# SyncE issues the stores of the rotated queries and keys, between its loads

### What does this kernel compute?

```
proj = x @ w_in + b_in                       # 1024 tokens, 1024 columns in
dq, dk, dv, iq, ik, iw, sq, sk, sv = split(proj)
dq, dk, iq, ik, sq, sk = rope(each)
score = sum_h iw[h] * relu(iq[h] . ik)       # indexer, causal
o_dsa = softmax attention of dq over the 256 best keys of score
o_swa = softmax attention of sq over a window of 128, with a sink per head
x = LN(alpha*x + concat(o_dsa, o_swa) @ w_o)
x = LN(alpha*x + cross_attention(x, mem))
x = LN(alpha*x + relu(x @ w_up)**2 @ w_down)
```

### Which lines change?

The four stores of each unit leave ScalarE's program and go into SyncE's, at the head of the passes for chunks 5, 6, 7, 8, 10 and 11, ahead of whatever else the pass issues. What each store waits for, and what waits for it to land, stays.

```diff
+            def store_roped(r):
+
+                _, what, hf = ROPE[r]
+                tok = slice(hf * HALF, (hf + 1) * HALF)
+                for part in range(2):
+                    for h in range(2):
+                        row = (BIAS_COLUMN[what] + h) * P
+                        if part == 0:
+                            sp.wait_ge(q_rounded, 2 * r + h + 1)
+                            src = q_hi[h][:].bitcast(F32)
+                        else:
+                            roped_split(sp, r, h)
+                            src = roped[r % 2][h][:]
+                        sp.dma_start(qk_dram[part, row:row + P, tok], src).then_inc(qk_stored[r % 2], 16)
...
             for c in range(2, C_MLP + 2):
+                for r in {5: (0, 1), 6: (2, 3), 7: (4, 5), 8: (6, 7, 8, 9), 10: (10, 11), 11: (12, 13)}.get(c, ()):
+                    store_roped(r)
                 if c == C_DQ:
...
-            def store_roped(r, part, h):
...
-                act.dma_start(qk_dram[part, row:row + P, tok], src).then_inc(qk_stored[r % 2], 16)
...
                     round_roped(r, h)
-                    store_roped(r, 0, h)
                 for n in carried[2:]:
                     rectify_scores(n)
-                if r < POOL_SPLIT:
-                    store_low(r)
-
-            def store_low(r):
-
-                for h in range(2):
-                    store_roped(r, 1, h)
...
-                    if v % 2 == 0 and r > POOL_SPLIT:
-                        store_low(r - 1)
...
-                if n == 4:
-                    store_low(len(ROPE) - 1)
```

### Where does the old version spend its time?

The page is one execution under the profiler, slowest core; times in us unless marked ns, Lnnn a source line. Parts: engine busy times, 40 slices in busy tenths (PEclk is TensorE's granted clock), DMA queues, the critical chain, the costliest instruction groups (busy, mean ns, idle before and its releaser), DMA issues.

```text
span 1490.4 us, 21072 instructions
## 1 busy us (share of the span) xinstructions
PE 1446.6 (97%) x7552; PEld 1233.3 (83%) x7552; DVE 1070.5 (72%) x2090; ACT 499.6 (34%) x1050; POOL 750.9 (50%) x583
## 2 busy tenths in 40 slices
PE   7999898999899999999999999999999999999997
PEld 7878788999899887888878788888888888888885
DVE  6678999888985335944339577776778777777757
ACT  3135688988876511222102211111111111111111
POOL 4340368677500033043430676766677767877612
PEclk9999999999999999999999999999999999999999
DMA  6446266666310043021110002020201111020202
GB/s 246 165 146 170 86 218 193 180 189 205 118 33 1 22 170 99 22 85 57 57 57 29 27 31 85 13 82 21 85 29 58 56 57 57 29 85 1 85 29 85
DMA packets 61478, 128.98 MB, mean 87 GB/s; under 512 B 6976, under 2 KB 34112, under 8 KB 53696
## 3 DMA queue, kind: packets, MB, share of 16 engines
q1 hardware_dynamic: 51008, 108.76, 22.2%
q10 hardware_dynamic: 10368, 18.88, 3.6%
HBM read 100.35 MB, written 27.26 MB: 86 GB/s over the span
## 4 chain that ended last, share of the span: by engine, by line
PE 90%; DVE 6%; POOL 2%; issue 1%; ACT 1%; DMA 0%; ACTq 0%; DVEq 0%; SPq 0%; POOLq 0%
PE banks L903 25%; PE banks L905 25%; PE banks L904 25%; PE banks L1112 4%; PE banks L960 2%; PE banks L961 2%; PE banks L1099 2%; PE banks L1121 2%; PE banks L1068 2%; POOL w_lo L814 1%; DVE score L1817 1%; PE banks L1048 1%; POOL w_hi L809 1%; DMA raw<-w_v_dram 0%; DVE h_buf L2196 0%
## 5 line engine op out<-in xcount | busy, mean ns | idle before, releaser
L809 POOL TENSOR_SCALAR w_hi<-raw 128x512 fp32r<-128x512 f32 x156 | 103.7, 692 | 407.2 <-PE banks L905 212.0
L2321 DVE TENSOR_TENSOR h_buf<-h_buf,banks 128x512 f32<-128x512 f32 x320 | 202.7, 679 | 13.1 <-PE banks L905 9.7
L814 POOL TENSOR_TENSOR w_lo<-raw,w_hi 128x512 fp32r<-128x512 f32 x156 | 206.9, 1358 | 0.0
L903 PE MATMUL banks<-act_hi,w_hi 128*128 128x512 f32 x512 | 199.9, 390 | 1.7 <-DVE act_lo L2175 1.7
L905 PE MATMUL banks<-act_hi,w_lo 128*128 128x512 f32 x512 | 199.9, 390 | 0.0
L904 PE MATMUL banks<-act_lo,w_hi 128*128 128x512 f32 x512 | 199.8, 390 | 0.0
L903 PE MATMUL banks<-seven_hi,hid_hi 128*128 128x512 f32 x392 | 152.6, 389 | 0.0
L904 PE MATMUL banks<-seven_lo,hid_hi 128*128 128x512 f32 x392 | 152.5, 389 | 0.0
L905 PE MATMUL banks<-seven_hi,hid_lo 128*128 128x512 f32 x392 | 152.5, 389 | 0.0
L903 PE MATMUL banks<-w_hi,act_hi 128*128 128x512 f32 x384 | 152.1, 396 | 0.0
L905 PE MATMUL banks<-w_hi,act_lo 128*128 128x512 f32 x384 | 149.8, 390 | 0.0
(11 more groups left out here) (221 smaller groups left out, 3481.6 us busy)
## 6 DMA issues: line engine op xcount, KB each, us to landing
raw<-w_down_dram SPq DMA_DIRECT2D x16, 1024.0 KB, 4.8
raw_up<-w_up_dram SPq DMA_DIRECT2D x14, 1024.0 KB, 4.8
q_tile<-qk_dram SPq DMA_DIRECT2D x176, 64.0 KB, 2.6
qk_dram<-q_hi ACTq DMA_DIRECT2D x28, 256.0 KB, 2.1
qk_dram<-roped ACTq DMA_DIRECT2D x28, 256.0 KB, 2.5
x_raw<-x_t_dram SPq DMA_DIRECT2D x8, 512.0 KB, 8.7
raw<-wk_mem_dram SPq DMA_DIRECT2D x4, 1024.0 KB, 5.3
raw<-wv_mem_dram SPq DMA_DIRECT2D x4, 1024.0 KB, 5.7
```

The costliest lines, as they stand in the source:

```text
L809: pool.tensor_scalar(w_hi[s][:, col], source[:, col], 1.0, 1.0, ALU.mult, ALU.mult)\
L814: pool.tensor_tensor(w_lo[s][:, col], source[:, col], w_hi[s][:, col].bitcast(F32), ALU.subtract).then_inc(w_ready, 1)
L903: pe.matmul(dst, lh, rh, start=(first and n == 0), stop=False)
L2321: ins = dve.tensor_tensor(out, out, ring_m[g % 6][:], ALU.add if way > 0 else ALU.subtract)
```

### What were the times without the change?

| | before |
|---|---|
| time, median of 3 runs | 1495.01 us (1494.51 to 1497.05) |
| profiled execution: time, span | 1492.25 us, 1490.4 us |
| busy over the span: PE, DVE, POOL, ACT | 97%, 72%, 50%, 34% |
| chain that ended last: PE, DVE, POOL, ACT | 90%, 6%, 2%, 1% |
| stores of `q_hi` by ScalarE: count, size, issue to landing | 28, 256 KB, 2.1 us |
| stores of `roped` by ScalarE: count, size, issue to landing | 28, 256 KB, 2.5 us |
| 60 to 90 us: PE, DVE, ACT busy | 28.94, 16.63, 3.13 us |
| 180 to 210 us: PE, DVE, ACT busy | 29.21, 28.66, 26.23 us |
| 210 to 240 us: PE, DVE, ACT busy | 27.92, 28.48, 25.25 us |
| 240 to 270 us: PE, DVE, ACT busy | 27.23, 27.41, 27.48 us |

### What happened to the run time?

Slower: a run takes 0.82% more time than it did.

| | before | after |
|---|---|---|
| time, median of 6 runs | 1494.47 us (1491.95 to 1497.05) | 1508.06 us (1501.04 to 1509.09) |
| ratio, 95% interval | | 1.0082 (1.0067 to 1.0098) |
| profiled execution: time, span | 1492.25, 1490.4 us | 1501.04, 1499.2 us |
| mean granted clock of the profiled execution | 0.996 | 0.992 |

The change costs 13.6 us in the medians. The execution that was profiled is the quickest of the six: its span is 8.8 us longer than before. The other five have clocks of 0.989 and 0.990 and no trace.

What follows compares the result with a forecast made beforehand. The prediction took TensorE to bound the stretch where the stores are issued, with VectorE close behind. Its terms, 2.6 + 3.5 - 1 = 5 us of loss, gave 1500 us, range 1494 to 1506 us.

Steps and rivals of the forecast that it cites:

- Direction and places: Slower by over 0.2% at chance 0.67, through added waits at index-key loads behind unit 3's stores and at unit 10's stores.
- First term: At the first indexer matmul: query loads begin near 86 us, behind the key loads, so TensorE loses about 2.6 us more.
- Second term: Unit 10's stores land late behind two loads; ScalarE stalls 7 to 10 us, 3.5 us reaching TensorE and GpSimd's weight split.
- Third term: On ScalarE, 56 issues taken away, credited with about 1 us because ScalarE is 1% of the chain that ended last.
- The strongest way to the other side: Stores overtake loads, landing in about 2 us; less loaded ScalarE answers VectorE's counts sooner: 1491.5 us, no separate chance given.

### Why was the prediction too low?

**The main cause.** The four stores of unit 10 (the 11th of 14 units of queries and keys) went behind two 1 MB weight loads in SyncE's order. With those four moved ahead of the two loads, and all else as in the change, the time fell from 1508.06 to 1497.15 us (ratio to before 1.0082 and 1.0012); with these four alone moved to SyncE in the kernel before, it rose from 1495.84 to 1503.10 us.

**Direction and places: right.** The prediction named two places where SyncE's fixed order makes TensorE wait: index-key loads that now stand behind unit 3's stores, and unit 10's stores behind two weight loads. With both mended, and all 56 stores still on SyncE, the kernel took 1494.50 us, ratio 0.9995 (0.9981 to 1.0009). A third loss of 0.9 to 1.0 us, between 153 and 193 us, shows in every trace with all stores on SyncE; its cause is open.

**First term, 2.6 us for query loads behind the key loads: right place and about the right size, in part by luck.** The key loads took 3.7 us to issue and not 4.8, and the query loads began at 83.97 us and not near 86. The gap ahead of the first indexer matmul grew by 2.1 us, from 1.06 to 3.19 us; the place costs 3.1 us in the trace, and beside the rest stands a lower clock (0.77 and 0.80 behind the gap) that the prediction did not count. Mending it brought 1497.15 down to 1494.50 us, 2.65 us, with intervals that overlap.

**Second term, 3.5 us (2.5 to 5) of a 7 to 10 us stall of ScalarE: the step that failed.** The stall had the forecast size: unit 10's stores took 8.3 to 10.2 us to land and ScalarE stood 9.72 us. The share of it that reaches TensorE and the weight split, half or less, was put down without a row behind it, and it was too small: the weight split behind the place came 8.8 us late in the trace, and 8.1 us were left three weight chunks further on.

- *How far the stall passes through.* The prediction let VectorE's next rotation and the score counts follow late, but not one behind the other. In ScalarE's order the counts come behind the stalled rounding, and in VectorE's order the settling of these counts comes ahead of the rotation. VectorE stood 7.1 us for them, and TensorE, which needs the bank that the rotation frees, 5.9 us.
- *What an idle TensorE does next.* The prediction had no term for it. The clock fell to 0.50 behind the gap and 11 matmuls ran per 4 us instead of 18. With 26 unused matmuls put into the gap the clock stayed at 1.00, and the split behind the place came 6.2 instead of 8.8 us late; three chunks further on it was 7.5 instead of 8.1 us, as TensorE then waited for VectorE and ScalarE. So in the trace the stall itself is most of the price and the clock 0.6 us of what lasts. The time fell from 1508.06 to 1505.06 us, with intervals that overlap, so what the clock costs in the end stays open. The Trainium skill says in "TensorE: Matmul & The Clock Gate", section "Part 1: The HAM clock gate", that the array's half rate is the default and that activity releases it; the trace agrees, 0.50 behind 5.91 us of idleness.

**Third term, 1 us back from ScalarE's 56 fewer issues: not shown.** With both places mended the ratio is 0.9995 (0.9981 to 1.0009), an interval that holds a gain of 1 us as well as none; in the trace of that kernel the way from GpSimd's split at 85.63 us to the one at 255.92 us took 170.3 us, 0.9 us longer than before. The Trainium skill says in "DMA: Bandwidth & Descriptors", section "Issuing engines are not separate DMA queues", that spreading issues over engines saves only the issuing sequencer's time; here that was 56 issues of about 0.33 us each on ScalarE, and no run shows that taking them away shortened the kernel.

**The strongest way to the other side, stores that land in about 2 us.** It did not come at unit 10. It did come for most of the others: over all 56 stores the medians on SyncE were 2.1 and 2.5 us, as on ScalarE. So a median landing time says little; the stores that somebody waited for were the exception.

**What stays open.** From GpSimd's split near 86 us to the one near 268 us the traces differ by 12.1 us: 3.1 us at the first place, 1.0 us between 155 and 193 us, 8.1 us at the second. The medians differ by 13.6 us, while the two spans of the traces differ by only 8.8 us. The five untraced runs took 1505.2 to 1509.1 us at clocks of 0.989 and 0.990, so more of each ran at the lower clock; in which stretches isn't shown.

### What carries over to other kernels?

Moving a DMA to another engine's program moves it to a place in that program's order: price each one that something waits for by the transfers issued just ahead of it there, not by the issue time saved. Follow a late landing through every engine's order up to the bottleneck, since a wait in front of unrelated work (the counts here) carries the stall further than the data does. A gap on TensorE can cost more than its length, as the clock fell behind both gaps here; but read the price some way further on too, since the engine that was waited for may still be late when the clock is full again (2.6 us of clock, of which 0.6 us were left).

### What was not expected of the hardware?

- The landing time hangs on how closely a store follows the loads, and another queue did not help. Right behind the two 1 MB loads, on the same queue, unit 10's stores took 8.3 to 10.2 us; ahead of them 2.2 to 3.5 us. Before, unit 11's stores on ScalarE's queue were issued from 207.6 us on, 1.6 us and more behind the second of these loads on SyncE's, and landed in 5.2 to 7.3 us. With both places mended they are on SyncE's own queue, issued from 3.0 us behind the same load on, and land in 5.7 to 6.3 us. In all three cases the first of the stores lands within 0.5 us of the second load (214.9 and 215.4 us on ScalarE's queue, 215.1 and 214.7 us on SyncE's, 216.1 and 215.6 us for unit 10). The Trainium skill says in "DMA: Bandwidth & Descriptors", section "Queues, rings and completion order", that a DMA engine takes turns between queues packet by packet; no run here shows a store that got past the loads by it.
- The same gap does not always lower the clock. Later in the kernel TensorE idles 2.36 or 2.37 us for VectorE, in every profile. In the kernel after the clock stayed full there, in the kernel with unit 10's stores ahead of the loads it fell. TensorE alone, first of the kernel after and then of that kernel:

```profile
530.00:540.00 10.00, 8.49 (x45) 1.00 0.96 345
```

```profile
520.00:530.00 10.00, 7.64 (x49) 0.83 0.59 194
```

  It stayed full in the kernel before too and fell in the profiles of the other three variants, those with both places mended, with unit 10's stores alone on SyncE and with matmuls put into the gap. The scatter between runs of one kernel goes with the clock: before, from 1491.1 us at 0.996 to 1497.4 us at 0.992. How much of it comes from this place isn't shown.
